# Weight pieces of a mixture of experts issued from two engines' queues instead of one

## The diff under test

The loop that issues the pieces of the written-out pairs becomes a generator `loads(eng, m)` which issues only the pieces of one expert of the pair. SyncE runs it with m = 0. ScalarE runs it with m = 1, one turn of it behind each turn of its own work. Each engine reads its own expert's number and waits for `halves_done` itself. The guest's pieces, the first steps' pieces and the pieces of the loop stay with SyncE.

```diff
+        def loads(eng, m):
+            own = {0: range(FIXED)[m]}
+            for i in range(ROUNDS):
+                for turn in range(TURNS):
+                    if turn in STEP_TURNS:
+                        nth = i * steps + STEP_TURNS.index(turn)
+                        ahead = {0: 7, 1: 8, 2: 0, 3: 9, 4: 10, 5: 11, 6: 0, 7: 12, 8: 13, 9: 0, 10: 14, 11: 15}.get(nth, nth + 4)
+                        at, step = ahead // steps, ahead % steps
+                        if ahead and at < ROUNDS:
+                            if at not in own:
+                                if at == FIXED // 2:
+                                    eng.wait_ge(self.items_ready.sem, self.items_ready.at(1))
+                                own[at] = expert_of(eng, at * 2 + m)
+                            eng.wait_ge(halves_done.sem, LEAD + nth + 1)
+                            self.moe_load(eng, 2 * step + m, own[at], at)
+                    yield
...
                 def rounds():
+                    others = loads(act, 1)
                     for i in range(ROUNDS):
-                        yield from pair(i)
+                        for _ in pair(i):
+                            next(others, None)
+                            yield
 
                 act.wait_ge(self.items_ready.sem, self.items_ready.at(1))
                 self.between(rounds(), guest["scalar"](act))
...
-                def rounds():
-                    own = {0: range(FIXED)}
...
-                                        own[at] = [expert_of(sp, at * 2 + m) for m in range(2)]
-                                    sp.wait_ge(halves_done.sem, LEAD + nth + 1)
-                                    for j in (2 * step, 2 * step + 1):
-                                        self.moe_load(sp, j, own[at][j % 2], at)
-                            yield
-
                 routing["sync"](sp)
-                self.between(rounds(), guest["sync"](sp))
+                self.between(loads(sp, 0), guest["sync"](sp))
```

## The program it belongs to

```python
def moe_ffn(h, router_w, router_b, w_mlp1, b_mlp1, w_mlp2, b_mlp2):
    xt = h.reshape(b * s, d)                       # 256 tokens, d = 1024
    logits = (xt @ router_w + router_b).astype(jnp.float32)
    top_vals, top_idx = lax.top_k(logits, TOP_K)   # 4 of 32
    top_w = jax.nn.softmax(top_vals, axis=-1)
    ...
    def expert_step(acc, params):
        u = xt @ w1 + b1                           # w1: 1024 x 2048
        glu = jnp.minimum(u[:, ::2], SWIGLU_LIMIT)
        lin = jnp.clip(u[:, 1::2], -SWIGLU_LIMIT, SWIGLU_LIMIT)
        a = glu * jax.nn.sigmoid(SWIGLU_ALPHA * glu) * (lin + 1)
        out = a @ w2 + b2                          # w2: 1024 x 1024
        return acc + gate_e[:, None] * out, None
```

## Where the time went without the edit

| what | value |
|---|---|
| time, median of 3 runs | 2382.97 us (2380.52 to 2384.88) |
| the profiled execution | 2382.32 us, span 2380.5 us |
| TensorE busy (PE) | 2248.7 us, 94% of the span |
| VectorE, ScalarE busy | 957.3 us, 660.2 us |
| up-projection matmuls on `ring` pieces (L2242) | 222.5 us, 1248 of 595 ns |
| up-projection matmuls on `moe_ring` pieces (L2242) | 227.7 us, 1280 of 595 ns |
| hardware queue q1 | 617.60 MB, 68.6% of 16 engines' span |
| granted TensorE clock | 0.988 of full speed |

### Profiler output for the unedited kernel

The page is one execution under the profiler, slowest core; times in us unless marked ns, Lnnn a source line. Parts: engine busy times, 40 slices in busy tenths (PEclk is TensorE's granted clock), DMA queues, the critical chain, the costliest instruction groups (busy, mean ns, idle before and its releaser), DMA issues. The chain is left out here.

```text
span 2380.5 us, 32660 instructions
## 1 busy us (share of the span) xinstructions
PE 2248.7 (94%) x13332; PEld 1427.9 (60%) x13332; DVE 957.3 (40%) x1734; ACT 660.2 (28%) x1062; POOL 114.8 (5%) x136
## 2 busy tenths in 40 slices
PE   7999999999999999999989988999999999889998
PEld 4866444434344444444447554778888878458997
DVE  3355322221122222221236665654344454666664
ACT  3343211101111111111033544342222253454433
POOL 0100000000000000000000041200000110111001
PEclk9999999999999999999999998999999999999999
DMA  9577899999999999999995444232332324445652
GB/s 348 143 289 277 340 394 418 420 419 419 421 419 420 419 418 421 419 421 418 421 360 193 142 142 145 78 97 74 112 106 68 118 79 147 150 153 142 179 180 85
DMA packets 229492, 619.68 MB, mean 260 GB/s; under 512 B 12096, under 2 KB 156480, under 8 KB 170848
## 3 DMA queue, kind: packets, MB, share of 16 engines
q1 hardware_dynamic: 229344, 617.60, 68.6%
HBM read 614.41 MB, written 1.05 MB: 259 GB/s over the span
## 5 line engine op out<-in xcount | busy, mean ns | idle before, releaser
L2242 PE MATMUL banks<-ring,moe_x 128*64 128x512 f32 (+1 forms) x1248 | 222.5, 595 | 27.1 <-DMA ring<-in_w_mlp 26.9
L2879 PE MATMUL banks<-ff_xhi,ff_whi 128*128 128x512 f32 (+1 forms) x704 | 238.0, 338 | 7.9 <-DVE ff_xlo L2775 7.3
L2879 PE MATMUL banks<-ff_xlo,ff_whi 128*128 128x512 f32 (+1 forms) x704 | 236.9, 336 | 0.0
L2879 PE MATMUL banks<-ff_xhi,ff_wlo 128*128 128x512 f32 (+1 forms) x704 | 236.9, 336 | 0.0
L2242 PE MATMUL banks<-moe_ring,moe_x 128*64 128x512 f32 (+1 forms) x1280 | 227.7, 595 | 1.2 <-DMA moe_ring<-in_w_mlp 1.2
L577 DVE TENSOR_TENSOR ff_wlo<-ring,ff_whi 128x2048 fp32r<-128x2048 f32 (+2 forms) x72 | 152.1, 2112 | 97.2 <-ACT ff_whi L568 94.8
L2486 DVE SCALAR_TENSOR_TENSOR res<-banks,mod,res 128x256 f32<-128x256 f32 x136 | 59.5, 479 | 302.8 <-PE banks L2263 292.6
L2242 PEld LDWEIGHTS banks<-ring,moe_x 128*64 128x64 f32 (+1 forms) x1248 | 71.0, 126 | 169.0 <-issue 168.7
L568 ACT CAST ff_whi<-ring 128x2048 fp32r<-128x2048 f32 (+2 forms) x72 | 126.8, 1761 | 124.8 <-PE banks L2911 118.3
L2242 PEld LDWEIGHTS banks<-moe_ring,moe_x 128*64 128x64 f32 (+1 forms) x1280 | 69.2, 126 | 147.8 <-issue 147.0
L2879 PEld LDWEIGHTS banks<-ff_xhi,ff_whi 128*128 128x128 f32 x704 | 133.7, 190 | 25.3 <-DVE ff_xlo L2775 7.9
(11 more groups left out here) (483 smaller groups left out, 3752.3 us busy)
## 6 DMA issues: line engine op xcount, KB each, us to landing
moe_ring<-in_w_mlp SPq DMA_DIRECT2D x190, 1024.0 KB, 11.3
ring<-in_w_mlp SPq DMA_DIRECT2D x188, 1024.0 KB, 13.4
ring<-in_w_ada SPq DMA_DIRECT2D x64, 1024.0 KB, 5.0
ring<-in_w_ffn_in SPq DMA_DIRECT2D x88, 512.0 KB, 5.1
ring<-in_w_in SPq DMA_DIRECT2D x60, 512.0 KB, 5.0
ring<-in_w_out SPq DMA_DIRECT2D x24, 512.0 KB, 4.5
ring<-in_w_ffn_out SPq DMA_DIRECT2D x32, 384.0 KB, 3.2
moe_ring<-in_vecs SPq DMA_DIRECT2D x21, 512.0 KB, 15.5
```

Of the source, the lines that this page charges most:

```text
L2242: mm = nc.tensor.matmul(u_bank[o][c:c + n_cols, :], x[:, kk, c:c + n_cols], piece(i, 2 * kk + m)[:, 512 * o:512 * o + 512], start=False, s ...
L2879: mm = nc.tensor.matmul(bank[:, 0:width], w[:, k, :], xp[:, k, :], start=(k == 0 and term == 0), stop=(k == KC - 1 and term == 2))
```

## Expected

The prediction took the DMA engines' bytes per second as the bound, with TensorE 3% behind. No byte moves and the terms sum to about 0, giving 2383 us, range 2370 to 2398.

## Measured

The edit cost 0.72% of the run time.

The changed kernel takes 2401.22 us, the median of 5 runs (2393.52 to 2403.55), against 2382.97 us before, also 5 runs. The ratio is 1.0072, 95% interval 1.0060 to 1.0084: slower by 18.2 us, and 3 us above the range I gave.

A forecast was written before the change was run, and what follows sets the result against it.

The forecast's parts named there:

- The DMA engines bound this part: In the written-out pairs from 420 us: DMA engines full at 419 to 420 GB/s, TensorE 3% behind.
- Moving the issue frees nothing: One of two issues per step, 0.33 us each, moves from SyncE to ScalarE; SyncE had time, so no gain.
- ScalarE's own work stands behind the same events and fits: At ScalarE's step waits: 0.33 us of issue and a 0.62 us cast fit before the gather's copy at 1.1 us.
- TensorE waits for ScalarE 1.2 us in all: In the written-out pairs, TensorE's waits for ScalarE total 1.2 us, beside 28.1 us for weights.
- Two queues bring a step's pieces in together: In each step: at 420 GB/s, 2.5 us a piece and 5.0 a step, with one queue or two.
- The way to slower: 21 guest pieces on SyncE's queue alone delay first expert's pieces: 26 us, 2409 us; slower by over 0.2%, chance 0.30.
- The first pair's second pieces wait for the tables, and that is free: In the first pair, second pieces wait for the tables while the DMA engines had idle time anyway; no cost.

## Review

### Why the prediction was wrong

I forecast no change at 2383 us with a range to 2398; the kernel took 2401.2 us, 18.2 us more than before. The main cause is the place of ScalarE's new waits. They stand ahead of the guest's casts and copies (the guest is the projection for the second block that runs beside the mixture), which ScalarE used to do some steps early. With both queues kept and only that work put ahead of the waits in turns 3 and 7 (of the 14 turns of a pair), the kernel took 2387.8 us beside 2381.7 us: 12.0 of the 18.2 us came back. The rest is the two queues falling out of step: with each guest transfer also split over both queues, each half behind the same step's weight piece, it took 2383.8 us beside 2382.7 us, the same within the measurement.

- **The DMA engines bound this part.** It fits. They moved 419 GB/s from 310 to 1220 us before, 413 after, and 418 once order and transfers were mended. 1.4% of 910 us is 13 us, and with the 6 us of the first pair that is the loss; as the bytes are fixed, this places the loss and does not prove its cause. TensorE's waits for weights hardly show it (28.1 us before, 27.9 after). TensorE is late first; then the queues have run low before the next pieces are issued. In one such place, 674 to 684 us, the rate was 369 GB/s; in the same stretch of that pair it had been 412.
- **Moving the issue frees nothing.** Right: an issue took 0.33 us on SyncE and 0.37 us on ScalarE, and the rate from 310 to 1220 us did not rise. The Trainium skill says the same (DMA: Bandwidth & Descriptors, "Issuing engines are not separate DMA queues"): transfers of all issuers run on the same 16 DMA engines, and a second issuer saves only issue time. The trace agrees: 421 GB/s from 620 to 650 us with two queues, 421 from 610 to 650 us with one.
- **ScalarE's own work stands behind the same events and fits.** This is the step that failed. I counted 0.33 us of issue and one cast of 0.62 us against the 1.1 us until the first copy of the gather (the matmuls that bring in the next pair's tokens), and put the cost at nothing. I read the order within one turn and did not ask how far ScalarE had run ahead. It was free in the step turns, so the guest's work in turn 7 was long done. In the first pair 3.7 us of it moved into the gather: activations and cast of 2.07 and 1.04 us from 268.5 to 284.4 us, and a cast of 0.61 us from 279.5 to 287.5 us. TensorE waited 2.58, 0.54 and 0.43 us, and the granted clock from 285 to 300 us was 0.77. In later pairs the late cast also held up VectorE, whose `moe_lin` TensorE then waited for 2.5 us in all, and TensorE waited 5.9 us more than before for the guest's copies `b_tok_c` and `b_lr`. With ScalarE only waiting and SyncE issuing everything, the kernel took 2389.2 us: the waits cost 6.9 us without any second queue. With the first pair alone left to SyncE it took 2394.0 us, 11.7 us above the kernel before instead of 18.2.
- **TensorE waits for ScalarE 1.2 us in all.** Misread: over the same stretch the kernel before has a second such wait, of 2.8 us at 988 us, for the guest's copy `b_tok_c`. It shows that ScalarE's guest work already had a place where TensorE waited for it.
- **Two queues bring a step's pieces in together.** Wrong behind a guest transfer: in 78 of 170 steps the two pieces landed more than 2 us apart. From 620 to 650 us the queues had 919 and 880 packets but 6.69 and 5.89 MB, as the guest's packets are 4096 bytes and the weights' 8192; the first expert's pieces then landed 4.2 to 4.8 us behind the second's. With the order mended and each guest transfer split, but ScalarE's half ahead of a weight piece and SyncE's behind it, the kernel took 2393.1 us beside 2381.7 us, and TensorE waited up to 2.7 us for a piece. The Trainium skill (DMA: Bandwidth & Descriptors, "Queues, rings and completion order") has the DMA engines take turns between queues packet by packet. The trace agrees in that the packets, and not the bytes, came out nearly equal; after how many of the profile's packets the engines switch, the counts do not show.
- **The way to slower.** I named this falling out of step as the strongest way, at 26 us. The mechanism is real, the size was wrong: with the order mended, splitting the guest transfers and placing their halves in step was worth 5 us (6.2 us above the kernel before, then 1.1 us). TensorE did not wait longer for pieces (27.9 us against 28.1). By issue and landing times the queues hold 14 to 18 us of work when the issues stop for 11 to 12 us, between turn 7 and turn 10 of a pair, so much of a skew is swallowed.
- **The first pair's second pieces wait for the tables, and that is free.** Not contradicted: with the order of ScalarE's work mended, the first pair took 55.4 us as before, although ScalarE still issued from the tables' arrival on.

One thing isn't settled: how the 12 us of the pairs behind the first divide between the waits as such, the 0.37 us issues ahead of ScalarE's copies, and the skew. With waits alone these pairs lost nothing in the trace. With the issues too and the skew taken out, by a split that adds one more issue ahead of the guest's cast, they lost 8 us. TensorE's waits for `moe_lin` go the same way: 0.6 us with waits alone, 2.5 us with one issue ahead of the cast, 5.7 us with two. Putting the guest's work ahead mends both.

### What to carry to other kernels

An issue put on a compute engine brings its wait with it, and that wait holds back everything behind it, also work that the engine used to do early because it was free. Before moving one, look in the timeline for when the engine really does its later work, not where it stands in the program, and put work that is ready ahead of the new wait. Look also at who waits for that work: here VectorE did, and TensorE behind it. When two queues feed one consumer that needs both, give them the same sequence of transfers, packets included, or the early half only takes up room.

### What the runs showed of the hardware

- Idle times of TensorE of 1.9 to 3.1 us were often, but not always, followed by 3.4 to 6.8 us at the lower clock level. 2.58 us in the first pair and 2.66 us in the kernel with the halves of the guest transfers out of step were; the kernel before had one of 2.75 us and kept its clock.
- Two full queues got nearly equal numbers of packets, whatever their size: 919 to 880 with 6.69 to 5.89 MB where one queue had smaller packets, 969 to 970 with 6.28 MB each where both had the same sizes.
- A queue that runs low costs rate before it is empty. Behind the first pair, where less than 3 us of transfers were left at the next issue, the 8 us around it ran at 285 to 379 GB/s in the changed kernel; with over 5 us left, at about 390 GB/s or more, in the kernel before, in the changed one, and in the one with the order and the guest transfers mended.
